# Scaling of a mixing result moved behind the last normed slice, and index products issued later and in turned order

## What was changed

In both layers the scaling of `bmix1` comes behind the eighth normed slice in place of the fourth. The forget gates are turned behind the fifth unit of `bqB`, ahead of the index products. The index products come behind the sixth, the seventh and the middle of the eighth unit, in the order 3, 2, 1 in place of 1, 2, 3 behind the fourth, fifth and sixth. ScalarE's relus and VectorE's scores follow the same order.

```diff
@@ -135,7 +135,7 @@
...
-JOBS_LAYER = ["mix1=0", "ss_at=1", "mix2=1", "qB=0", "ix1=1", "ix2=1", "ix3=1", "lf=1", "qA=1", "kA=0", "vA=1",
+JOBS_LAYER = ["mix1=0", "ss_at=1", "mix2=1", "qB=0", "lf=1", "ix3=1", "ix2=1", "ix1=1", "qA=1", "kA=0", "vA=1",
...
@@ -1081,20 +1081,20 @@
                                        kII[r0:r0 + HD, 0:n], start=True, stop=True)
                     mm.then_inc(S["index_dots"], 1)
 
-                some("bqB", range(4))
-                pe.wait_ge(S["kk_copied"], l * 2 + 1)
-                index_dots(1)
-                some("bqB", [4])
-                index_dots(2)
-                some("bqB", [5])
-                index_dots(3)
-                some("bqB", [6])
+                some("bqB", range(5))
                 o = fill("blf", l)
                 read_out(pe, "bmix2", l)
                 for b in range(NB):
                     mm = pe.transpose(o[0:H, b * P:b * P + P], mix2[:, b, MF:MF + H], ident)
                 mm.then_inc(S["forget_turned"], 1)
-                some("bqB", [7])
+                some("bqB", [5])
+                pe.wait_ge(S["kk_copied"], l * 2 + 1)
+                index_dots(3)
+                some("bqB", [6])
+                index_dots(2)
+                unit(ps[jobs.half["bqB"]], "bqB", KD - 1, stream, l, part=[0, 1])
+                index_dots(1)
+                unit(ps[jobs.half["bqB"]], "bqB", KD - 1, stream, l, part=[2, 3]).then_inc(weights_used, 1)
                 linear("bqA", stream, l)
                 linear("bkA", stream, l)
                 some("bvA", range(5), tokens=NB)
@@ -1768,28 +1768,27 @@
                 done(act, "bmix2", l)
                 evac(mix2, banks(jobs.half["bmix2"], w=MIX2), jobs.half["bmix2"])
                 round_units("bqB", l, 0, [4, 5], 512)
+                act.wait_ge(S["forget_turned"], l * 2 + 1)
+                h = jobs.half["blf"]
+                evac(fx[0:H, :], ps[h][0:H, 0:T], h, ACT.Identity, bias=fbias[0:H, :])
+                round_units("bqB", l, 0, [6, 7], 512)
                 act.wait_ge(S["roped"], PRIMED + l * 5 + 1)
                 for r in (0, HD):
                     ins = act.activation(kII[r:r + HD, :], mix1[HD:P, 2, :], ACT.Copy)
                 ins.then_inc(S["kk_copied"], 1)
 
                 def index_relu(b):
-                    act.wait_ge(S["index_dots"], l * 3 + b)
-                    act.wait_ge(S["index_scored"], PRIMED + l * 3 + b - 1)
+                    act.wait_ge(S["index_dots"], l * 3 + 4 - b)
+                    act.wait_ge(S["index_scored"], PRIMED + l * 3 + 3 - b)
                     h = jobs.half[f"bix{b}"]
                     evac(relu[:, :, 0:(b + 1) * P], banks(h, w=(b + 1) * P), h, ACT.Relu)
 
-                round_units("bqB", l, 0, [6, 7], 512)
-                index_relu(1)
+                index_relu(3)
                 round_units("bqA", l, 0, [0], 512)
                 index_relu(2)
                 round_units("bqA", l, 0, [1], 512)
-                index_relu(3)
-                round_units("bqA", l, 0, [2], 512)
-                act.wait_ge(S["forget_turned"], l * 2 + 1)
-                h = jobs.half["blf"]
-                evac(fx[0:H, :], ps[h][0:H, 0:T], h, ACT.Identity, bias=fbias[0:H, :])
-                round_units("bqA", l, 0, [3], 512)
+                index_relu(1)
+                round_units("bqA", l, 0, [2, 3], 512)
                 for r in (0, HD):
                     ins = act.activation(kBH[r:r + HD, :], mix1[0:HD, 2, :], ACT.Copy)
                 ins.then_inc(S["stack_high"], 1)
@@ -2586,10 +2585,10 @@
                 if l == 0:
                     dve.wait_ge(S["token_root"], NB + 1)
                     link(dve.reciprocal(rms[:, :], rms[:, :]))
-                    split_norm("bss_at", both, l, between=scaled_mix, at=3)
+                    split_norm("bss_at", both, l, between=scaled_mix, at=KD - 1)
                 else:
                     inverse_root("bss_at", l)
-                    split_norm("bss_at", vec[:, W_AT:W_AT + KD], l, between=scaled_mix, at=3)
+                    split_norm("bss_at", vec[:, W_AT:W_AT + KD], l, between=scaled_mix, at=KD - 1)
 
                 def rope(name, buf, n, ops=(0, 1, 2)):
 
@@ -2610,7 +2609,7 @@
                 wi = stat[:, 96:112].rearrange("p (b h) -> p b h", h=4)
                 link(dve.tensor_scalar(wi, mix2[:, :, MW:MW + 4], float(4 ** -0.5 * 64 ** -0.5), None, ALU.mult))
                 steps = link
-                for b in range(1, NB):
+                for b in range(NB - 1, 0, -1):
                     n = (b + 1) * P
                     read_out(dve, f"bix{b}", l)
                     steps(dve.tensor_scalar(score[b], relu[:, 0, 0:n], wi[:, b, 0:1], None, ALU.mult))
```

## What the kernel has to compute

```python
h = rmsnorm(x, attn_norm[l])
z = h @ w_in[l]
(qA, kA, vA, fA, qB, kB, vB, qI, kI, wI, ...) = split(z)
yA = forgetting_attention(qA, kA, vA, fA, forget_bias[l])       # F = cumsum(log_sigmoid(fA + bias))
yB = dsa_attention(rope(qB), rope(kB), vB, rope(qI), rope(kI), wI)
# in dsa_attention, for each block of 128 queries:
dots = einsum('bqhd,bsd->bqhs', qi, ki)                         # 4 index heads of width 64
score = einsum('bqhs,bqh->bqs', relu(dots), wi * w_scale)
score = where(causal, score, neg)
_, sel = top_k(score, 128)
```

## Where the time went without the edit

| | |
|---|---|
| median of 3 runs | 3037.11 us (3036.61 to 3038.03) |
| the profiled execution | 3039.78 us, its span 3037.8 us |
| TensorE (PE) busy | 2988.0 us, 98% |
| VectorE (DVE), ScalarE (ACT), GpSimd (POOL) busy | 46%, 42%, 46% |
| TensorE on the chain that ended last | 89% |
| mean granted TensorE clock | 0.997 |

### Profiler output for the unedited kernel

One profiled execution on the slowest core, in us unless ns is written; L12 is line 12 of the kernel. 1 busy time (PEld: TensorE's weight loads), 2 busy tenths in 40 slices (PEclk: granted clock), 3 DMA queues, 4 the chain that ended last, 5 costly groups with the idle time before them and its releaser, 6 DMA issues.

```text
span 3037.8 us, 39928 instructions
## 1 busy us (share of the span) xinstructions
PE 2988.0 (98%) x15302; PEld 2438.1 (80%) x15302; DVE 1391.3 (46%) x2189; ACT 1289.9 (42%) x2219; POOL 1398.2 (46%) x1002
## 2 busy tenths in 40 slices
PE   8999999999999999999999999999999999999998
PEld 7778887788888777878888888878787788878887
DVE  7874351421113878562116433168776520264322
ACT  5443443433333446554234444244564533354432
POOL 5345574444444543234455454554332354544543
PEclk9999999999999999999999999999999999999999
DMA  5234242233333423223333333244231233333332
GB/s 158 83 112 144 87 132 91 77 97 97 99 97 85 142 69 89 53 67 87 97 93 99 94 97 99 83 109 138 68 91 42 64 98 97 97 94 97 97 97 71
DMA packets 214891, 287.61 MB, mean 95 GB/s; under 512 B 42682, under 2 KB 122610, under 8 KB 213042
## 3 DMA queue, kind: packets, MB, share of 16 engines
q1 hardware_dynamic: 212210, 279.88, 31.5%
q0 software_dynamic: 880, 2.99, 0.3%
q10 hardware_dynamic: 1616, 2.23, 0.2%
HBM read 269.80 MB, written 4.72 MB: 90 GB/s over the span
## 4 chain that ended last, share of the span: by engine, by line
PE 89%; DVE 6%; ACT 2%; POOL 1%; issue 1%; DMA 0%; ACTq 0%; SPq 0%; DVEq 0%
PE half L732 80%; PE half L1169 1%; PE half L1155 1%; PE half L1226 1%; POOL wL L2917 1%; PE half L1138 1%; PE half L1133 1%; DVE arena L2082 1%; DVE arena L2681 1%; DVE arena L2715 1%; PE half L987 0%; PE half L1004 0%; DVE rms L2073 0%; PE half L1212 0%; DVE arena L2706 0%
## 5 line engine op out<-in xcount | busy, mean ns | idle before, releaser
L2917 POOL TENSOR_TENSOR wL<-slot,wH 128x512 fp32r<-128x512 f32 (+1 forms) x976 | 1366.5, 1407 | 1610.1 <-ACT wH L1336 1609.0
L1336 ACT ACTIVATE wH<-slot 128x512 fp32r<-128x512 f32 (+1 forms) x976 | 603.4, 625 | 1229.3 <-PE half L732 1223.7
L732 PE MATMUL half<-nH,wH 128*128 128x512 f32 x2336 | 922.6, 395 | 8.1 <-POOL wL L2917 3.1
L732 PE MATMUL half<-nH,wL 128*128 128x512 f32 x2336 | 910.2, 390 | 0.0
L732 PE MATMUL half<-nL,wH 128*128 128x512 f32 x2336 | 909.7, 389 | 0.0
L732 PE MATMUL half<-arena_split,wH 128*128 128x512 f32 (+1 forms) x2432 | 735.8, 385 | 1.7 <-issue 0.8
L732 PEld LDWEIGHTS half<-nH,wH 128*128 128x128 f32 x2336 | 438.5, 188 | 119.7 <-issue 20.2
L732 PEld LDWEIGHTS half<-arena_split,wH 128*128 128x128 f32 x2432 | 451.2, 188 | 94.6 <-issue 3.4
L732 PEld LDWEIGHTS half<-nH,wL 128*128 128x128 f32 x2336 | 438.5, 188 | 92.6
L732 PEld LDWEIGHTS half<-nL,wH 128*128 128x128 f32 x2336 | 438.8, 188 | 89.2 <-issue 1.4
L732 PE MATMUL half<-arena_split,wL 128*128 128x512 f32 (+1 forms) x1216 | 466.4, 384 | 0.0
(11 more groups left out here) (351 smaller groups left out, 2656.5 us busy)
## 6 DMA issues: line engine op xcount, KB each, us to landing
slot<-in_w_in SPq DMA_DIRECT2D x344, 256.0 KB, 2.7
slot<-in_w_up SPq DMA_DIRECT2D x440, 128.0 KB, 2.2
slot<-in_w_down SPq DMA_DIRECT2D x132, 256.0 KB, 2.6
slot<-in_w_branch SPq DMA_DIRECT2D x64, 256.0 KB, 2.6
slot<-in_w_out SPq DMA_DIRECT2D x48, 256.0 KB, 2.8
slot<-in_w_gate SPq DMA_DIRECT2D x88, 128.0 KB, 2.1
arena<-arena SPq DMA_DIRECT2D x40, 256.0 KB, 4.4
slot<-in_w_proj_b SPq DMA_DIRECT2D x16, 256.0 KB, 2.9
```

The lines of the kernel that those rows point to most:

```text
L732: mm = pe.matmul(dst, lhsT, rhs, start=(k == 0 and m == 0), stop=(k == last and m == 2))
L1336: act.activation(wH[:, p, 0:cols], slot[:, s, 0:cols], ACT.Copy).then_inc(weights_high, 1)
L2917: pool.tensor_tensor(wL[:, p, 0:cols], slot[:, s, 0:cols], plainly(wH[:, p, 0:cols]), ALU.subtract)\
```

## Expected

TensorE, busy 98% of the span, was taken as the bound, so only its stands and slow running count. Per layer -3.4 + 4.9 + 0.7 + about 0.6 = +2.8, about +5.5 us in all: 3042.5 us, range 3038 to 3047.

## On the chip

Run time stayed within half a per cent, up by 0.24%.

| | before | after |
|---|---|---|
| median of 10 runs on one chip | 3036.91 us (3036.30 to 3041.42) | 3044.81 us (3043.72 to 3046.88) |
| ratio | | 1.0024, 95% interval 1.0014 to 1.0034 |
| profiled execution | 3039.78 us, span 3037.8 | 3044.42 us, span 3042.4 |
| TensorE busy | 2988.0 us | 2989.3 us |
| mean granted clock | 0.997 | 0.997 |

The change made the kernel slower by 7.9 us by the medians, 0.24%.

What follows compares the result with a forecast made beforehand.

Steps and rivals of the forecast that it cites:

- The side: The whole kernel: predicted slower than before, about +5.5 us in all.
- main mechanism: Index products in both layers: one PSUM half and one relu buffer make TensorE wait, 4.9 us lost for 3.4 won.
- largest chance, 0.53: The whole kernel: a time within 0.2% of before, chance 0.53.
- the case that had 0.42: The whole kernel: slower than before by over 0.2%, chance 0.42.
- the sum: Both layers: -3.4 + 4.9 + 0.7 + about 0.6 = +2.8 us a layer, about +5.5 us in all.
- Two new waits a layer: TensorE behind the largest and middle index products: waits of about 2.4 and 2.5 us for relus, 4.9 us a layer.
- The gain of 3.4 us a layer by the late scaling: Second mixing product: late scaling removes a 1.69 us stand and 1.7 us of slow clock, 6.8 us in all.
- The rotated index keys, copied late: Ahead of the index products: keys copied about 3.5 us later, roughly covered by two units; 0.5 to 1 us a layer allowed.
- The new pauses lower the clock: TensorE around the new waits: slower clock costs up to 1.7 us a layer, partly hidden in the second wait.
- The way to the other side: Index scores: short enough that neither new wait opens, so the 6.8 us gain stays and the time is 3030.5 us.

## Review

### Why the prediction was right, and what it missed

The forecast was 3042.5 us in a range of 3038 to 3047, slower than before; measured were 3044.81 us and a ratio of 1.0024. The side and the main mechanism held; the forecast lay 2.3 us too low. Its largest chance, 0.53, was for a change within 0.2%; the 0.24% measured lies just beyond, in the case that had 0.42. One term was missing, the wait for GpSimd, and that the sum still came near is partly luck (see the sum below).

**Main cause.** The index products were moved from places behind the fourth to sixth unit of the query product to places behind the sixth, seventh and half of the eighth. All three use one half of PSUM and one relu buffer, so product, relu, score and next relu form a chain, and behind its first product TensorE now had one unit and two half units to run in place of four whole units. Where the chain is longer than that work, TensorE stands. In the second layer the largest relu, its score and the middle relu ran from 2043.47 to 2051.46 us, while TensorE had work to 2049.44 us only. With a second buffer for the middle relu, nothing else altered, the kernel took 3033.2 us where the changed kernel took 3044.81 (0.9984 and 1.0024 of the kernel before), and the waits of 2.03 and 2.31 us in the first layer and 2.07 and 0.72 us in the second were gone. The later places make this loss and not the turned order: with the products in rising order at the same places the kernel took 3044.42 us. Turned order at the old places was not tried.

**Two new waits a layer, 2.4 us ahead of the smallest product and 2.5 us ahead of the next linear.** Right: 2.03 and 2.31 us in the first layer. In the second, 2.07 and 0.72 us, because the slow clock ran between them: the smallest product took 2.08 us instead of 1.13 and used up most of the second wait. That is not a property of the layer: with the scaling put back early the short second wait, 0.73 us, was in the first layer and the long one, 2.31 us, in the second.

**The gain of 3.4 us a layer by the late scaling.** It was half right. The stand of 1.69 us for VectorE and the fall of the clock behind it, 1.7 us, did go. But TensorE, no longer held up, came to the low parts of the weights before GpSimd had them: 0.88 us of waiting in each layer. This term was not in the sum; it alone would have raised the forecast by 1.8 us, to 3044.3. Its cause was there before the change: ScalarE rounded the last three of these weights, and GpSimd started their low parts, only when ScalarE had finished the normed slices. TensorE's slow run behind the stand hid that. The stand alone does not: with only the scaling put back, TensorE stood 1.69 us in both layers; where the clock then fell to 0.72 it did not wait for GpSimd, and where the clock stayed full it waited 0.80 us. So the 1.7 us of slow clock had some 0.9 us of waiting under them, and the late scaling gained 1.69 + 1.7 - 0.88 = 2.5 us where the clock would have fallen and 1.69 + 0.80 - 0.88 = 1.6 us where it would not.

**The rotated index keys, copied late, hold up the largest product by 0.5 to 1 us.** Somewhat less: 0.43 and 0.35 us. Putting the scaling back early left 0.3 us of it, so it is ScalarE's order (forget gates and weight units ahead of the copy) rather than the late scaling that sets it.

**The new pauses lower the clock, up to 1.7 us a layer, partly hidden in the second wait.** Right. The granted clock was 0.88 and 0.55 in the two stretches of 3 us from 1015 us in the first layer, behind both waits, where it costs its full price (3 x 0.12 + 3 x 0.45 = 1.7 us), and 0.57 from 2051 to 2055 us in the second, where the last wait took most of it up. A granted clock of 0.5 is 1.2 GHz, full is 2.4 GHz. The Trainium skill, TensorE: Matmul & The Clock Gate (What's actually happening), names these same two levels. The trace agrees: before the change the 204-column matmuls started 0.21 us apart in the slow stretch and 0.11 us apart outside it.

**The sum.** From the norm to the third linear the first layer took 110.61 us instead of 106.04 and the second 108.92 instead of 106.79. By the rows, first layer: waits 0.88 + 0.43 + 2.03 + 2.31 and clock 1.7 make 7.4, less 1.69 + 1.7 of before is +4.0 of the +4.6 measured; the half microsecond left is not explained by these rows. Second layer: 0.88 + 0.35 + 2.07 + 0.72 + 1.7 = 5.7, less 1.69 + 0.54 + 1.7 = 3.9, is +1.8 of +2.1. Of these 6.7 us about 2 are given back in the attention steps, whose waits for VectorE fell from 6.2 to 3.9 us; the profiled pair differs by 4.6 us, the medians by 7.9, and the profiled execution of before lay 2.9 us above its median. What its other executions did better is not shown.

The forecast had added up +5.6 us before rounding, and these rows add up to +5.8, which is nearer than its terms were. The wait for GpSimd was missing, 1.8 us in both layers. Against that the two waits and the clock together came to 10.5 us instead of 11.0, the keys to 0.8 instead of 1.4, and 0.54 us of waiting ahead of the transposes of the forget gates went away, which the sum did not have either. That these offset each other is luck.

**The way to the other side.** It was named as scores short enough that neither wait opens, at 3030.5 us. The second buffer makes that case: 3033.2 us against 3038.09 of the kernel before on that chip, 4.9 us faster instead of the 6.6 between that price and before's time then known. The difference of 1.7 us is about the wait for GpSimd, 0.88 us twice, which that price left out; but the interval of the measured gain, 2 to 8 us, is too wide to show it by the times.

**The turned order** was neither gain nor loss that can be told from the times: with the products in rising order at the same later places the kernel took 3044.42 us, with one wait of 2.3 us a layer in place of two.

### What to carry to other kernels

When small steps of a chain (product, evacuation, arithmetic, next product) are threaded between units of a long linear, count the work that is left behind each step to the end of the linear against the chain from buffer to buffer; moving them later takes that work away. A stand and a slow stretch that are removed uncover the next wait close behind them (here 0.88 us for GpSimd), so look at which other producer would have been late. A second buffer that lets two steps of the chain run apart can be worth more (about 12 us here) than the order of them (no difference that the times show).

### What the runs showed of the hardware

The same pause is not always followed by a slow clock. With the products in rising order TensorE stood 2.28 us ahead of the next linear in the first layer and 2.30 us in the second, behind like work; windows of TensorE, first layer, then second:

```profile
1015.00:1018.00 3.00, 3.00 (x13) 1.00 0.13 17
1018.00:1021.00 3.00, 3.00 (x15) 1.00 0.52 163
2051.00:2054.00 3.00, 2.79 (x8) 0.66 0.00 0
2054.00:2057.00 3.00, 3.00 (x11) 0.77 0.63 175
```

It stayed full in one and fell in the other, 3 x 0.34 + 3 x 0.23 = 1.7 us. With the scaling put back, the 1.69 us stand of the second layer likewise left the clock at 1.00 (window 2023 to 2029 us), where before the change it fell to 0.72. So a difference of two single profiles is uncertain by 1.7 us for each such place. The mean granted clock of each execution bears this out in part: of the ten with the products in rising order, the three at 0.998 took 3040.47 to 3042.27 us, the three at 0.997 took 3044.14 to 3044.80 us, and the four at 0.996 took 3042.54 to 3046.93 us. At which places the clock fell in them is not shown.

The last score ran slow beside GpSimd. Timelines of VectorE and of GpSimd, first layer, after:

```profile
1016.94 3.33 DVE L2617 SCALAR_TENSOR_TENSOR arena<-arena,small 128x256 f32<-128x256 f32 x3
```

```profile
1017.11 2.87 POOL L2916 TENSOR_TENSOR wL<-slot,wH 128x512 fp32r<-128x512 f32 x2 [3.38 <-ACT wH L1336]
```

The same three steps took 1.53 us with the second buffer, when no GpSimd instruction lay over them; there GpSimd's steps lay over the middle score instead, whose three steps took 3.74 us where the changed kernel took 2.83. The Trainium skill, SBUF — State Buffer (SBUF: two separate sides), says that VectorE with two inputs in SBUF and GpSimd take a shared pair of ports in turns, one blocking the other for a whole instruction. That these three steps took 1.8 us longer agrees with it in kind. That one blocks the other for the whole of the time in its row is not shown: 1.53 us of VectorE and twice 1.28 us (one such GpSimd step before the change) make 4.1 us, and both were done in 3.33 us. That score is the last of the three, so it held up the search for the best keys and not the index products.
